# Token norms' squares and sums moved into the residual products, constants of a second block loaded earlier

### What is the reference?

```python
def rms_norm(x, w):
    xf = x.astype(jnp.float32)
    y = xf * lax.rsqrt(jnp.mean(xf * xf, axis=-1, keepdims=True) + EPS)
    return (y * w.astype(jnp.float32)).astype(x.dtype)

# first block, per layer (context tokens alike, except in the last layer)
x = x + g1 * merge(att, rec, four, w_out[li], dt)
x = x + g2 * conv_ffn(modulate(rms_norm(x, norm2_w[li]), sh2, sc2), ...)
...
return rms_norm(x, final_norm_w)   # the second block's stream
# second block, per layer: a norm, three mixers and a product that is added to x;
# then a norm, and a sum over chosen experts' rows that is added to x
```

### What was edited?

The squares of a chunk are taken right after its residual addition, and TensorE sums chunk c - 1 after the product of chunk c, in a bank of ScalarE's rotation. Between the blocks VectorE takes scaling and squares in turn. The new constants, but for the 3 x 128 columns that both tables share, are loaded in the first block's last layer, and the second root comes ahead of the bias lines.

```diff
@@ -296,29 +296,23 @@
 
-def norm_vector(dve, cnt, sem, k, src, tok, dst=None):
-
-    dst = k.xn if dst is None else dst
-    x, y = src[:, :, tok[0]:tok[1]], dst[:, :, tok[0]:tok[1]]
-    for c in range(DC):
-        dve.tensor_tensor(y[:, c, :], x[:, c, :], x[:, c, :], ALU.mult).then_inc(sem.square_chunk_ready, 1)
-    dve.wait_ge(sem.root_ready, cnt.next("root_ready"))
-    dve.nop().then_inc(sem.dve_bank_free, 1)
-    cnt.next("dve_bank")
-
-
-def norm_tensor(pe, cnt, sem, k, tok, dst=None):
-    dst = k.xn if dst is None else dst
+def square_chunks_vector(dve, sem, src, dst, tok, c, chunks=1):
+
+    x, y = src[:, c:c + chunks, tok[0]:tok[1]], dst[:, c:c + chunks, tok[0]:tok[1]]
+    dve.tensor_tensor(y, x, x, ALU.mult).then_inc(sem.square_chunk_ready, chunks)
+
+
+def norm_sum_tensor(pe, cnt, sem, k, tok, dst, c):
+
     n = tok[1] - tok[0]
-    pe.wait_ge(sem.dve_bank_free, cnt["dve_bank"] + 1)
-    bank = k.bank["dve"][cnt["dve_bank"] % BANKS]
-    k.root_banks.append(cnt["dve_bank"])
-    for c in range(DC):
-        pe.wait_ge(sem.square_chunk_ready, cnt.next("square_chunk_ready"))
-        ins = pe.matmul(bank[:, 0:n], k.ones, dst[:, c, tok[0]:tok[1]],
-                          start=(c == 0), stop=(c == DC - 1))
-    ins.then_inc(sem.dve_bank_filled, 1)
-    cnt.next("dve_bank")
+    if c == 0:
+        pe.wait_ge(sem.act_bank_free, cnt["act_bank"] + 1)
+    bank = k.bank["act"][cnt["act_bank"] % BANKS]
+    pe.wait_ge(sem.square_chunk_ready, cnt.next("square_chunk_ready"))
+    ins = pe.matmul(bank[:, 0:n], k.ones, dst[:, c, tok[0]:tok[1]], start=(c == 0), stop=(c == DC - 1))
+    if c == DC - 1:
+        ins.then_inc(sem.act_bank_filled, 1)
+        cnt.next("act_bank")
 
...
@@ -332,6 +326,15 @@
     act.activation(ap, ap, ACT.Exp, scale=-0.5).then_inc(sem.root_ready, 1)
+    act.wait_ge(sem.root_ready, cnt.next("root_ready given"))
+
+
+def token_root_scalar(act, cnt, sem, k, n):
+    act.wait_ge(sem.act_bank_filled, cnt.next("act_bank"))
+    bank = k.bank["act"][(cnt["act_bank"] - 1) % BANKS]
+    act.activation(k.rms[:, 0:n], bank[:, 0:n], ACT.Ln, bias=k.eps[:, 0:1], scale=1.0 / D).then_inc(sem.act_bank_free, 1)
+    act.wait_ge(sem.act_bank_free, BANKS + cnt["act_bank"])
+    act.activation(k.rms[:, 0:n], k.rms[:, 0:n], ACT.Exp, scale=-0.5).then_inc(sem.root_ready, 1)
     act.wait_ge(sem.root_ready, cnt.next("root_ready given"))
...
@@ -1152,6 +1155,9 @@
             cnt.next("dve_bank")
+            if 2 * j + m > 0:
+                norm_sum_tensor(pe, cnt, sem, k, (t0, TOK), k.xn, 2 * j + m - 1)
+    norm_sum_tensor(pe, cnt, sem, k, (t0, TOK), k.xn, DC - 1)
 
...
@@ -1165,7 +1171,8 @@
         ins.then_inc(sem.dve_bank_free, 1)
-    dve.wait_ge(sem.dve_bank_free, BANKS + cnt["dve_bank"])
+        dve.wait_ge(sem.dve_bank_free, BANKS + cnt["dve_bank"])
+        square_chunks_vector(dve, sem, k.x, k.xn, (tokens_of(l), TOK), c)
 
...
@@ -1298,7 +1308,7 @@
 
-    norm_vector(dve, cnt, sem, k, k.x2, (0, SEQ), k.xn2)
+    dve.wait_ge(sem.root_ready, cnt.next("root_ready"))
     w = k.v2(l, which)
...
@@ -2245,6 +2259,10 @@
         cnt.next("dve_bank")
+        for c in range(2 * j - 2, 2 * j) if j else ():
+            norm_sum_tensor(pe, cnt, sem, k, (0, SEQ), k.xn2, c)
+    for c in range(DC - 2, DC):
+        norm_sum_tensor(pe, cnt, sem, k, (0, SEQ), k.xn2, c)
 
...
@@ -2433,7 +2451,8 @@
         dve.tensor_tensor(x, bank.rearrange("p (c n) -> p c n", c=2), x, ALU.add).then_inc(sem.dve_bank_free, 1)
-    dve.wait_ge(sem.dve_bank_free, BANKS + cnt["dve_bank"])
+        dve.wait_ge(sem.dve_bank_free, BANKS + cnt["dve_bank"])
+        square_chunks_vector(dve, sem, k.x2, k.xn2, (0, SEQ), 2 * j, 2)
 
...
@@ -2754,16 +2772,15 @@
                 merge_tensor(pe, cnt, sem, k, l)
-                norm_tensor(pe, cnt, sem, k, tok)
                 ffn_up_tensor(pe, cnt, sem, k, l)
...
                 ffn_down_tensor(pe, cnt, sem, k, l)
-            norm_tensor(pe, cnt, sem, k, (CTX, TOK))
+            for c in range(DC):
+                norm_sum_tensor(pe, cnt, sem, k, (0, SEQ), k.xn2, c)
             pe.wait_ge(sem.tables2_loaded, 16)
...
             for l in range(DEPTH):
-                norm_tensor(pe, cnt, sem, k, (0, SEQ), k.xn2)
                 project2_tensor(pe, cnt, sem, k, RWKV_STEPS)
...
@@ -2804,30 +2819,33 @@
                 attention_scalar(act, cnt, sem, k, l)
+                if l == DEPTH - 1:
+                    act.wait_ge(sem.rel_ready, cnt.next("rel_ready"))
+                    act.dma_start(tables[:, 3 * P:T2_W], a["tables2"][:, 3 * P:T2_W]).then_inc(sem.tables2_loaded, 16)
+                    act.dma_start(k.rel[0:32, :], a["rel_bias_2"]).then_inc(sem.rel_loaded, 16)
                 hgrn_scalar(act, cnt, sem, k, l)
...
                 inverse_root_scalar(act, cnt, sem, k, k.sq[:, 0:2, t0:TOK], DHA, k.eps[:, 0:1])
-                inverse_root_scalar(act, cnt, sem, k, k.rms[:, 0:TOK - t0], D, k.eps[:, 0:1])
+                token_root_scalar(act, cnt, sem, k, TOK - t0)
                 modulate_scalar(act, cnt, sem, k, l, 1, t0)
...
                     ada_scalar(act, cnt, sem, k, ADA_LAST, DEPTH * ADA_PANELS)
-            inverse_root_scalar(act, cnt, sem, k, k.rms[:, 0:SEQ], D, k.eps[:, 0:1])
+            token_root_scalar(act, cnt, sem, k, SEQ)
             act.wait_ge(sem.block1_done, cnt.next("block1_done"))
-
-            act.dma_start(tables[:, 0:T2_W], a["tables2"]).then_inc(sem.tables2_loaded, 16)
-            act.dma_start(k.rel[0:32, :], a["rel_bias_2"]).then_inc(sem.rel_loaded, 16)
+            token_root_scalar(act, cnt, sem, k, SEQ)
             bias_line_scalar(act, cnt, sem, k)
...
             for l in range(DEPTH):
+                if l > 0:
+                    token_root_scalar(act, cnt, sem, k, SEQ)
                 act.dma_start(k.lora[0:64, 0, :], a["rwkv_w2_2"][l]).then_inc(sem.lora_loaded, 16)
...
                 act.dma_start(k.sinks, a["swa_sinks_2"][l:l + 1, :].to_broadcast([P, 8])).then_inc(sem.sinks_loaded, 16)
-                inverse_root_scalar(act, cnt, sem, k, k.rms[:, 0:SEQ], D, k.eps[:, 0:1])
                 project2_scalar(act, cnt, sem, k, RWKV_STEPS)
...
@@ -2875,18 +2898,20 @@
                 residual_vector(dve, cnt, sem, k, l, 16)
-                norm_vector(dve, cnt, sem, k, k.x, (t0, TOK))
+                dve.wait_ge(sem.root_ready, cnt.next("root_ready"))
                 normalise_vector(dve, cnt, sem, k, (t0, TOK))
...
                 residual_vector(dve, cnt, sem, k, l, 40)
-            norm_vector(dve, cnt, sem, k, k.x, (CTX, TOK))
+            dve.wait_ge(sem.root_ready, cnt.next("root_ready"))
             for c in range(DC):
-                ins = dve.scalar_tensor_tensor(k.x2[:, c, :], k.x[:, c, CTX:TOK], k.v1(0, "final")[:, c:c + 1],
-                                               k.rms[:, 0:SEQ], ALU.mult, ALU.mult)
-            ins.then_inc(sem.dve_done, 1)
-            dve.wait_ge(sem.dve_done, cnt.next("dve_done"))
-            dve.memset(k.rel[32:64, :], NEG).then_inc(sem.rel_ready, 1)
-            dve.wait_ge(sem.rel_ready, cnt.next("rel_ready given"))
+                dve.scalar_tensor_tensor(k.x2[:, c, :], k.x[:, c, CTX:TOK], k.v1(0, "final")[:, c:c + 1],
+                                         k.rms[:, 0:SEQ], ALU.mult, ALU.mult).then_inc(sem.dve_done, 1)
+                cnt.next("dve_done")
+                if c > 0:
+                    dve.wait_ge(sem.dve_done, cnt["dve_done"] - 1)
+                    square_chunks_vector(dve, sem, k.x2, k.xn2, (0, SEQ), c - 1)
+            dve.wait_ge(sem.dve_done, cnt["dve_done"])
+            square_chunks_vector(dve, sem, k.x2, k.xn2, (0, SEQ), DC - 1)
             dve.nop().then_inc(sem.block1_done, 1)
```

More of the change, by code:

```diff
@@ L2111, in branches_tensor @@
             cnt.next("dve_bank")
+            if 2 * j + m > 0:
+                norm_sum_tensor(pe, cnt, sem, k, (0, SEQ), k.xn2, 2 * j + m - 1)
+    norm_sum_tensor(pe, cnt, sem, k, (0, SEQ), k.xn2, DC - 1)
 def branches_vector(dve, cnt, sem, k, l):
@@ L2132, in branches_vector @@
         dve.tensor_tensor(k.x2[:, c, :], bank[:, 0:SEQ], k.x2[:, c, :], ALU.add).then_inc(sem.dve_bank_free, 1)
-    dve.wait_ge(sem.dve_bank_free, BANKS + cnt["dve_bank"])
+        dve.wait_ge(sem.dve_bank_free, BANKS + cnt["dve_bank"])
+        square_chunks_vector(dve, sem, k.x2, k.xn2, (0, SEQ), c)
 LAG = 22
@@ L2740, in _ @@
             pe.wait_ge(sem.cond_ready, cnt.next("cond_ready"))
-            norm_tensor(pe, cnt, sem, k, (0, TOK))
+            for c in range(DC):
+                norm_sum_tensor(pe, cnt, sem, k, (0, TOK), k.xn, c)
             ada_tensor(pe, cnt, sem, k, 0, ADA_FIRST)
@@ L2744, in _ @@
                 tok = (tokens_of(l), TOK)
-                if l > 0:
-                    norm_tensor(pe, cnt, sem, k, (0, TOK))
                 project_tensor(pe, cnt, sem, k, l)
@@ L2792, in _ @@
             cnt.next("vectors_ready given")
-            inverse_root_scalar(act, cnt, sem, k, k.rms[:, 0:TOK], D, k.eps[:, 0:1])
```

(8 more changed lines are left out.)

### What does the profiler show before the change?

The page is one execution under the profiler, slowest core; times in us unless marked ns, Lnnn a source line. Parts: engine busy times, 40 slices in busy tenths (PEclk is TensorE's granted clock), DMA queues, the critical chain, the costliest instruction groups (busy, mean ns, idle before and its releaser), DMA issues.

```text
span 4260.5 us, 38201 instructions
## 1 busy us (share of the span) xinstructions
PE 3551.4 (83%) x14180; PEld 2189.8 (51%) x14180; DVE 1856.8 (44%) x4250; ACT 891.1 (21%) x2038; POOL 1203.9 (28%) x1091
## 2 busy tenths in 40 slices
PE   7989899999978989997987666678997897766667
PEld 3457344444567877885772222226885783222223
DVE  1046223301162413444466666652543546666664
ACT  2053111101141102004322112111201612112112
POOL 0002000000020000000057777772000017777775
PEclk8999899999969999998999999999898999999999
DMA  5248122222203444224379999995224159999997
GB/s 182 72 131 264 45 74 79 94 74 79 72 9 119 136 133 137 69 50 120 109 289 375 357 357 374 358 390 205 71 56 114 50 190 346 366 354 367 371 373 316
DMA packets 424975, 823.15 MB, mean 193 GB/s; under 512 B 25504, under 2 KB 290902, under 8 KB 424535
## 3 DMA queue, kind: packets, MB, share of 16 engines
q0 software_dynamic: 147744, 538.77, 33.6%
q1 hardware_dynamic: 268238, 271.76, 20.4%
q10 hardware_dynamic: 8808, 10.17, 1.0%
HBM read 819.54 MB, written 4.22 MB: 193 GB/s over the span
## 4 chain that ended last, share of the span: by engine, by line
PE 52%; DMA 15%; issue 13%; POOL 11%; DVE 4%; ACT 3%; SPq 1%; ACTq 0%; DVEq 0%; POOLq 0%
PE bank L1183 11%; DMA main<-in_peer_v,ints 9%; PE bank L513 7%; POOL main L2450 6%; PE bank L1263 5%; PE bank L1336 5%; PE bank L2229 5%; DMA scratch<-in_peer_v,ints 5%; POOL scratch L2450 4%; PE bank L1149 2%; PE bank L2086 2%; PE bank L1502 2%; PE bank L2193 2%; PE bank L862 1%; PE bank L2106 1%
## 5 line engine op out<-in xcount | busy, mean ns | idle before, releaser
L2229 PE MATMUL bank<-main,scratch 128*128 128x512 f32 x1196 | 592.8, 621 | 253.7 <-DMA main<-in_peer_v,ints 237.0
L2229 PEld LDWEIGHTS bank<-main,scratch 128*128 128x128 f32 x1196 | 207.9, 192 | 635.6 <-issue 390.9
L2229 PE MATMUL bank<-scratch 128*128 128x512 f32 x788 | 385.5, 613 | 166.7 <-DMA scratch<-in_peer_v,ints 158.7
L2450 POOL DMA_INDIRECT main<-in_peer_u,ints x308 | 343.6, 1116 | 590.0 <-DVE ints L2343 495.7
L2419 DVE CUSTOM_DVE_ANT_0 main<-main 128x1024 f32<-128x1024 f32 x308 | 375.2, 1225 | 286.1 <-DMA main<-in_peer_u,ints 284.4
L1183 PE MATMUL bank<-main,ring 128*128 128x512 f32 (+1 forms) x1408 | 459.4, 490 | 11.2 <-ACT main L497 11.2
L1336 PE MATMUL bank<-xreg,ring 128*128 128x256 f32 (+1 forms) x1760 | 401.8, 387 | 10.4 <-DVE xreg L1304 10.4
L2290 ACT ACTIVATE scratch<-tables,scratch 128x128 f32<-128x128 f32 x496 | 180.7, 396 | 988.2 <-PE bank L2229 671.7
L2450 POOL DMA_INDIRECT main<-in_peer_v,ints x308 | 351.6, 1142 | 93.9 <-issue 54.9
L1183 PEld LDWEIGHTS bank<-main,ring 128*128 128x128 f32 x1408 | 270.2, 192 | 200.4 <-issue 180.1
L1336 PEld LDWEIGHTS bank<-xreg,ring 128*128 128x128 f32 (+1 forms) x1760 | 333.7, 193 | 62.6 <-issue 15.2
(11 more groups left out here) (390 smaller groups left out, 4350.8 us busy)
## 6 DMA issues: line engine op xcount, KB each, us to landing
ring<-in_w_in SPq DMA_DIRECT2D x78, 1024.0 KB, 5.1
ring<-in_w_ada SPq DMA_DIRECT2D x48, 1024.0 KB, 5.4
ring<-in_w_up SPq DMA_DIRECT2D x44, 1024.0 KB, 5.0
ring<-in_w_out SPq DMA_DIRECT2D x16, 1024.0 KB, 5.0
ring<-in_w_down SPq DMA_DIRECT2D x16, 1024.0 KB, 4.9
ring<-in_peer_wq SPq DMA_DIRECT2D x16, 1024.0 KB, 5.2
ring<-in_nsa_ck_w SPq DMA_DIRECT2D x16, 512.0 KB, 5.5
ring<-in_nsa_cv_w SPq DMA_DIRECT2D x16, 512.0 KB, 10.7
```

Source lines behind the costliest of these rows:

```text
L2229: ins = pe.matmul(banks[half], k.diag[:, d % DIAGS, :], k.gather[n % slots][:, half * 512:half * 512 + 512], start=first, stop=last)
L2450: pool.indirect_dma_start(k.gather[n % slots], None, tables[table], bass.IndirectOffsetOnAxis(ap=k.expert[:, t, h * TOPK + i:h * TOPK + i ...
```

### How fast was the old version?

| what | value |
|---|---|
| time, median of 3 | 4257.3 us |
| the profiled execution, its time / its span | 4262.26 us / 4260.5 us |
| TensorE matmul busy | 3551.4 us (83%), 14180 instructions |
| VectorE busy | 1856.8 us (44%), 4250 instructions |
| ScalarE busy | 891.1 us (21%), 2038 instructions |
| GpSimd busy | 1203.9 us (28%), 1091 instructions |
| granted TensorE clock, mean | 0.952 of full |
| chain that ended last | PE 52%, DMA 15%, issue 13%, POOL 11%, DVE 4%, ACT 3% |

### Faster or slower?

New time over old: 0.9964, so close to no change.

| | before | after |
|---|---|---|
| median of 20 executions | 4252.63 us | 4235.84 us |
| ratio of the times, 95% interval | | 0.9964 (0.995 to 0.9978) |
| span of the profiled execution | 4260.5 us | 4218.9 us |
| TensorE matmul busy | 3551.4 us | 3549.6 us |

The ratio means 15.3 us less (9.4 to 21.3).

What follows compares the result with a forecast made beforehand. The prediction took a serial chain to bound the time between the blocks, TensorE the products around other norms, and VectorE the stretch after the experts. Savings of 14.8 + 1.0, about 16 us, gave 4241 us, range 4228 to 4255.

Steps and rivals of the forecast that it cites:

- The chain's new length: Between the two blocks, from the first block's last sums to the second block's first projection: 15.0 us against 33.0, 18.0 saved.
- seven sums only move into the product: Between the blocks, seven of the eight sums stand inside the down product and lengthen it by 3.2 us, leaving 14.8 net.
- The way to a slower time: Some 48 interruptions of products and transposes cost TensorE 0.6 us each beyond the sums, 29 us, giving about 4270 us.
- I count nothing: At the other norms of residuals, TensorE is continuous and sums only move into the product, so no saving was counted.
- The experts' end: After the experts, VectorE paces; additions and squares in turn take about 5.3 us, two sums 0.9, saving some 0.5, twice.
- The later stages should only shift: Stages after the changed places should start earlier, with no other change.
- The sum: Whole kernel: 14.8 us between the blocks plus 1.0 after the experts, about 16 us saved.

### Why was the prediction right in the main, and where it missed?

**The main cause.** The gain comes from the order of work between the two blocks, where a serial chain sets the time: the second root no longer waits for the load of the constants, the bias lines and ScalarE's DMA issues, and squares are taken in turn with the scalings. From the last residual addition of the first block to the first projection of the second it took 34.13 us before and takes 16.38 now; in second traces 34.72 and 16.39. With only the order there and the early constants changed, and all sums after their products as before, the kernel took 4231.64 us, ratio 0.9956 (0.9938 to 0.9974). With only the sums inside the products it took 4245.76 us, ratio 0.9992 (0.9971 to 1.0012). The full change gave 0.9964 (0.995 to 0.9978). How much of the shorter chain reaches the end of the kernel is told below; it is less than the whole.

**The chain's new length: right.** The prediction added one chunk's sum, a root, eight scalings and squares in turn, one sum, a root and a first product, and got 15.0 us in place of 33.0. The trace has 15.38 in place of 33.04. It held because each term was read from a row of the same operation on the same size, and because it took out what ScalarE did in its own order and not only what the profile called a wait. Putting the second root back behind the bias lines and the DMA issues cost 7.2 us of this chain; loading the constants late, with the root first, cost 2.8. With everything put back but the sums inside the products, the chain from the last addition was 30.35 us, 14.0 longer. The two single prices do not add up to 14.0. With only the load put back, it runs while the second root is made; in the old order the bias lines wait for the load and the root for the bias lines, one behind the other.

**That seven sums only move into the product: right.** The prediction took 3.2 us back for them. From the start of the last down product to the projection it took 112.47 and 113.91 us in two traces of the kernel before, 98.23 in both of the changed one, and 98.38 with the new order but the sums after the product: where the sums stand is worth 0.15 us there. The gain over the whole stretch is 14.2 to 15.7 us, for 14.8 predicted.

**The way to a slower time: it did not come.** The prediction feared that some 48 interruptions of products and transposes would cost 0.6 us each beyond the sums. At the second layer's merge the product with six sums inside took 33.02 us (1284.10 to 1317.12), so 30.44 without these sums of 0.43 each, where it took 30.71 before. An interruption cost nothing there.

**"I count nothing" for the other products: a little too low.** TensorE works on chunk 6's sum in the gap in which it waits for the last residual and square, so one sum per norm is hidden. In the branch products this was 0.55 us (35.68 to 35.13). At the first layer's down product of the first block the stage from that product to the next projection fell from 168.4 to 165.9 us. The hidden sum, here over 512 tokens, is 0.9 of those 2.4. With the new order but the sums after the products the stage took 168.3 again, so the 2.4 belong to the place of the sums; how the other 1.5 come about was not traced.

**The experts' end: wrong in sign.** The prediction expected 0.5 us saved, twice, because VectorE's additions and squares in turn come to 5.3 us. Additions and squares took 6.10 us (4197.23 to 4203.33). It left out that a square waits for the addition of the same chunk, which starts it 0.80 us after an addition of 0.69, and that TensorE makes transposes and sums in one order too: a transpose for VectorE's next addition stands behind the sums of an earlier chunk, and these wait for squares. The wait for a transpose is 0.4 of the 0.8 us beyond 5.3, the handovers are the rest; the last sums took 1.13 in place of 0.9. At the last layer additions and sums took 7.28 us, where they took 6.78. From the transposes to the next projection, after the first layer's experts, the three traces without the interleaving have 10.38 to 10.49 us and the five with it 10.88 to 13.40. Where the granted clock of that stretch was 0.95 or 0.98 it took 0.4 us more, where it was 0.85 1.7 more, and in two traces where it was 0.75 2.9 more. Whether the interleaving brings the lower clock or only meets it was not isolated.

**"The later stages should only shift": not so.** The projection started 19.4 us earlier in the profiled pair, the first layer's branch products only 12.1 us earlier. In between, the first recurrence solve ran 84 us at a granted clock of 0.90 of full in all five traces with the new order, and at 1.00 in all three with the old. From the first projection to the branch products the three traces with the old order took 384.1 to 384.5 us and the five with the new one 390.6 to 393.3, so about 7.2 us were handed back. From the solve's start to the branch products it is 277.7 us in the mean against 272.3, which is 5.4 of them. The length goes with the granted clock: 270.0 us at a mean of 0.92, 279.7 at 0.88, and in the second layer's same code 267.0 at 0.92 and 283.5 at 0.86. In the old order 17 us at half clock (1.2 GHz) fell on the chain between the blocks, where TensorE was busy for 5.75 of 16.9 us; in the new one 17 us at half clock fell into the solve, where it was busy throughout. Two of the three traces with the old order also have 17 us at half clock in the solve, but later in it, so this shift is not the whole account. What moves the stretches was not isolated, and the second layer's solve was on average 4.8 us shorter in the five traces than in the three, so the balance over the kernel stays open.

**The sum.** 16 us were forecast and 15.3 measured, the time 4235.84 us for 4241. Part of that closeness is luck. From the start of the last down product to the first layer's branch products the kernel before took 496.5 and 498.2 us in two traces and the changed one 489.6 and 491.5: of the 14.2 to 15.7 us that the chain gave, 6.8 are left there. With the 2.4 at the first layer's down product that is 9.2 of the 15.3, before the loss at the experts' ends. The rest was not located: the stages behind differ between executions of one kernel by more. So the forecast total agrees with the measured one, but not term by term. The profiled pair's 41.6 us isn't the change's worth. 26.5 of them are in the expert stages (768.2 to 749.2 and 764.0 to 756.5 us), whose code is the same; over the eight traces these took 749.2 to 768.2 and 754.6 to 768.9 us, the second traces of the two kernels differ by 6.1 and -0.7, and the two spans by 18.0.

### What carries over to other kernels?

Where two dependent norms follow each other with little else to do, write down the queue of each engine between them: what ScalarE does ahead of a root delays the root even where nothing needs it there (by 7.2 us here), and such work can stand behind the root. Taking sums into a product that TensorE already fills moves them and saves about one chunk's sum (0.55 us at the branch products here); where VectorE sets the pace, as after the experts, it lost 0.4 us or more. Here a stage behind the shorter chain ran at a lower clock in every trace with the new order, so measure the gain past such stages too. For a change of a third of a per cent, compare stage by stage over several traces, since stages that the change does not touch differ between executions by more than the change.

### What did the runs show of the hardware?

TensorE's clock: stages of identical code took different times with the place of the stretches at half clock. The first 84 us of the second block's first recurrence solve had 561 matmul records at a granted clock of 1.00 in the kernel before and 531 at 0.90 in the changed one. The clock fell there to 0.51 while TensorE was busy for all of 17.00 us, behind 38 us in which it was busy for 37.05 at full clock, so the fall is not explained by an idle engine. The Trainium skill, "TensorE: Matmul & The Clock Gate", section "What's actually happening", says that throttled is the default and activity releases it; the chain between the blocks agrees (0.51 of full with TensorE busy for 5.75 of 16.90 us), the fall inside the solve does not.

Loads of activation tables: each of the two roots between the blocks holds two ACT_TABLE_LOADs of 1.28 us, one ahead of Ln and one ahead of Exp, in a root of 3.5 us. The Trainium skill, "ScalarE: Activation LUTs", section "Table sets: the hidden batching unit", says that one set has both functions, so that Ln followed by Exp needs one load. Between the blocks the traces have two, and the root after the last experts has one, ahead of Exp; whether a load can go was not tried.
